# Second layer norm of the middle stages split between VectorE and GpSimd, attention one projection later

**Trace summary.** The page is one execution under the profiler, slowest core; times in us unless marked ns, Lnnn a source line. Parts: engine busy times, 40 slices in busy tenths (PEclk is TensorE's granted clock), DMA queues, the critical chain, the costliest instruction groups (busy, mean ns, idle before and its releaser), DMA issues.

```text
span 1661.0 us, 27414 instructions; the slowest of 8 cores (1638.8 to 1661.0 us)
## 1 busy us (share of the span) xinstructions
PE 1340.7 (81%) x8636; PEld 658.0 (40%) x8636; DVE 962.6 (58%) x1941; ACT 743.7 (45%) x1334; POOL 204.8 (12%) x255
## 2 busy tenths in 40 slices
PE   3466763568899799998798999888899998886994
PEld 2242442223344355443443444344344443432441
DVE  1341356434556488666674666656757675666744
ACT  1343232244574466434644544465355445534520
POOL 1120110101121000122210001213000021210001
PEclk9787665688899999999999999999999999987997
DMA  9999969977993533795234444753344442232441
GB/s 168 193 211 204 198 169 282 191 186 157 171 175 102 193 121 128 166 246 168 77 127 153 153 152 153 174 163 114 129 158 153 153 174 80 102 134 82 153 153 76
DMA packets 65437, 259.21 MB, mean 156 GB/s; under 512 B 8226, under 2 KB 29858, under 8 KB 41586
## 3 DMA queue, kind: packets, MB, share of 16 engines
q1 hardware_dynamic: 52482, 211.36, 37.9%
q0 software_dynamic: 12816, 46.11, 19.1%
HBM read 258.57 MB, written 60.45 MB: 192 GB/s over the span
## 4 chain that ended last, share of the span: by engine, by line
PE 53%; DMA 17%; DVE 13%; issue 8%; ACT 5%; POOL 2%; DVEq 1%; ACTq 0%; SPq 0%; POOLq 0%
PE pb L546 30%; PE pb L553 11%; PE pb L869 7%; DMA Wb<-W 6%; DMA sb_wbuf<-W 4%; DVE sb_stat L1129 2%; DMA sb_wbuf<-Wb 2%; DVE sb_S L1252 2%; DMA metakv<-sb_kv 1%; POOL sb_rs L1422 1%; DMA sb_xTb<-cwv 1%; ACT sb_tg L977 1%; ACT sb_xe L1006 1%; DMA ss_s0f<-s 1%; DMA hs<-ss_s0f 1%
## 5 line engine op out<-in xcount | busy, mean ns | idle before, releaser
L546 PE MATMUL pb<-sp_ke,sb_wbuf 128*128 128x512 bf16 x1408 | 314.4, 381 | 2.7 <-ACT sp_ke L1074 1.5
L546 PEld LDWEIGHTS pb<-sp_ke,sb_wbuf 128*128 128x128 bf16 x1408 | 136.4, 98 | 160.9 <-issue 7.4
L553 PE MATMUL pb<-sb_wbuf,sb_xTb 128*128 128x512 bf16 x576 | 144.0, 400 | 9.9 <-ACT sb_v_st L957 4.6
L553 PE MATMUL pb<-sb_wbuf,sp_xTb 128*128 128x512 bf16 x576 | 142.8, 397 | 9.7 <-DMA sb_wbuf<-Wb 9.2
L546 PE MATMUL pb<-sb_xTb,sb_wbuf 128*128 128x512 bf16 x448 | 108.2, 400 | 21.1 <-DMA sb_wbuf<-Wb 6.5
L1219 DVE TENSOR_TENSOR sb_xe<-sb_xe,sb_masks 128x512 bf16<-128x512 bf16 x136 | 62.2, 477 | 85.4 <-ACT sb_xe L1006 83.1
L977 ACT ACTIVATE sb_tg<-pb 128x512 f32<-128x512 f32 x108 | 63.8, 594 | 106.9 <-PE pb L553 104.0
L1091 ACT ACTIVATE sp_rg<-pb 128x512 f32<-128x512 f32 x88 | 52.6, 598 | 128.0 <-PE pb L546 128.0
L546 PE MATMUL pb<-sp_xTb,sb_wbuf 128*128 128x512 bf16 x448 | 103.1, 383 | 6.4 <-ACT sb_v_st L957 3.4
L869 PE MATMUL pb<-sb_wbuf,sb_xe 128*128 128x512 bf16 x448 | 98.3, 379 | 0.0
L546 PE MATMUL pb<-ss_xTw,sb_wbuf 128*128 128x256 bf16 (+1 forms) x288 | 43.1, 313 | 53.4 <-DMA sb_wbuf<-W 36.8
(11 more groups left out here) (261 smaller groups left out, 2237.3 us busy)
## 6 DMA issues: line engine op xcount, KB each, us to landing
sb_wbuf<-Wb SPq DMA_DIRECT2D x134, 1024.0 KB, 5.1
sb_wbuf<-W POOLq DMA_DIRECT2D x24, 1024.0 KB, 15.8
Wb<-sb_wbuf SPq DMA_DIRECT2D x24, 1024.0 KB, 12.8
Wb<-W POOLq DMA_DIRECT2D x11, 1024.0 KB, 13.0
sb_xe<-xtok SPq DMA_DIRECT2D x34, 256.0 KB, 5.8
y<-sp_x SPq DMA_DIRECT2D x16, 512.0 KB, 3.0
ss_s0f<-s SPq DMA_DIRECT2D x8, 512.0 KB, 5.4
ss_kTc<-s SPq DMA_DIRECT2D x8, 512.0 KB, 5.6
```

Source lines behind the costliest of these rows:

```text
L546: ins = pe.matmul(pb[b][:, 0:n], lhsT=w[:, k, c4 * 128:(c4 + 1) * 128], rhs=rhs(k), start=(k == 0), stop=(k == 7))
L553: ins = pe.matmul(pb[b][0:m, :], lhsT=lhs(k), rhs=w[:, k, :], start=(k == 0), stop=(k == 7))
```

**Old kernel.**

- time, median of 3: 1666.51 us
- profiled execution, its time: 1662.05 us
- its span, slowest core (core 7): 1661.0 us
- PE busy (matmuls): 1340.7 us, 81%
- DVE (VectorE) busy: 962.6 us, 58%
- ACT (ScalarE) busy: 743.7 us, 45%
- POOL (GpSimd) busy: 204.8 us, 12%
- mean granted TensorE clock, core 7: 0.905
- chain that ended last: PE 53%, DMA 17%, DVE 13%, issue 8%, ACT 5%, POOL 2%

**Computes.**

```python
z = x @ w_in                                   # q, k, v, hq, hf, hi, hg, ga, gb
o_attn = sliding_window_attention(q, k, v)     # window 128, 16 meta tokens, sinks
o_hg   = rms_norm(hgrn(hq, hf, hi)) * silu(hg) # gated linear recurrence
merged = sigmoid(ga) * o_attn + sigmoid(gb) * o_hg
x = layer_norm(ALPHA * x + merged @ w_out, ln1_g, ln1_b)
u, val = split(x @ w_up); h = gelu(causal_conv(u)) * val
x = layer_norm(ALPHA * x + h @ w_down, ln2_g, ln2_b)   # "ln2"
# layer_norm(x) = (x - mean) * rsqrt(var + 1e-5) * g + b, over 1024 columns
```

**Patch.** In the order, ln2 of a row becomes three steps, ln2s, ln2m and ln2, at three successive dense steps, and the list of attention and recurrence steps (`back`) gets an empty entry at its front, so that each of them comes one dense projection later. For stages 1 to 3, VectorE takes only the statistics of a row, at ln2s; GpSimd, at ln2, takes the reciprocal root, centers and scales the row, multiplies it by the gain and adds the bias. Stages 0 and 4 keep the VectorE passes, as separate steps.

```diff
         if st == 2:
-            put(0, ("ln2", 4))
+            put(0, ("ln2s", 4), ("ln2m", 4), ("ln2", 4))
+        back.insert(0, [])
         for n in range(max(len(dense), len(back))):
-            if st > 1 and n % 4 == 2 and n < 16:
-                put(st - 1, ("ln2", n // 4))
+            if st > 1 and n % 4 and n < 16:
+                put(st - 1, (("ln2s", "ln2m", "ln2")[n % 4 - 1], n // 4))
...
-    put(NST - 1, *[("ln2", j) for j in range(4)])
+    for j in range(4):
+        put(NST - 1, ("ln2s", j), ("ln2m", j), ("ln2", j))
...
-            def layer_norm(which, st, j, src, gi):
+            def ln_stats(which, st, j, src):
                 n = XTN[st, j] % 2
+                if which == "ln2" and 0 < st < NST - 1 and j > 1:
+                    dve.wait_ge(*G["ln_px"].at("c", st, j - 2))
+                elif which == "ln1" and st > 1 and j == 0:
+                    dve.wait_ge(*G["ln_px"].at("c", st - 1, 3))
                 for hh in range(2):
                     dve.bn_stats(out=stat6[n][:, hh, :], in_=src[:, hh * 512:(hh + 1) * 512]).then_inc(*G["ln_bn"].up(which, st, j, hh))
                 dve.wait_ge(*G["ln_bn"].at(which, st, j, 1))
                 dve.bn_aggr(out=mv[n][:], in_=stat6[n][:].rearrange("p a s -> p (a s)")).then_inc(*G["ln_mv"].up(which, st, j))
+
+            def ln_center(which, st, j, src, gi):
+                n = XTN[st, j] % 2
                 dve.wait_ge(*G["ln_mv"].at(which, st, j))
                 dve.scalar_tensor_tensor(out=src, in0=src, scalar=mv[n][:, 0:1], in1=lnp[:, gi, :], op0=ALU.subtract, op1=ALU.mult).then_inc(*G["ln_xg"].up(which, st, j))
+
+            def ln_scale(which, st, j, src, gi):
+                n = XTN[st, j] % 2
                 dve.wait_ge(*G["ln_xg"].at(which, st, j))
...
-                elif kind == "ln2":
+                elif kind == "ln2s":
                     j = s[1]
                     dve.wait_ge(*G["res2"].at(st, 1, j))
-                    layer_norm("ln2", st, j, t["x1"][:, row(st, j), :] if st else tga[:, :], 2)
+                    ln_stats("ln2", st, j, t["x1"][:, row(st, j), :] if st else tga[:, :])
+                elif kind in ("ln2m", "ln2") and 0 < st < NST - 1:
+                    return
...
                     rsqrt(rs[n][:], mv[n][:, 1:2], LN_EPS, "ln_rs", kind, st, j)
+                    if 0 < st < NST - 1:
+                        x1 = t["x1"][:, row(st, j), :]
+                        pool.wait_ge(*G["ln_rs"].at(kind, st, j))
+                        pool.tensor_scalar(out=x1, in0=x1, scalar1=mv[n][:, 0:1], scalar2=rs[n][:], op0=ALU.subtract, op1=ALU.mult).then_inc(*G["ln_px"].up("c", st, j))
+                        pool.wait_ge(*G["ln_px"].at("c", st, j))
+                        pool.tensor_tensor(out=x1, in0=x1, in1=lnp[:, 2, :], op=ALU.mult).then_inc(*G["ln_px"].up("g", st, j))
+                        pool.wait_ge(*G["ln_px"].at("g", st, j))
+                        pool.tensor_tensor(out=x1, in0=x1, in1=lnp[:, 3, :], op=ALU.add).then_inc(*G["ln_px"].up("b", st, j))
...
                 elif kind == "ln2":
                     j = s[1]
-                    sp.wait_ge(*G["ln2"].at(st, j))
+                    sp.wait_ge(*(G["ln_px"].at("b", st, j) if 0 < st < NST - 1 else G["ln2"].at(st, j)))
```

More of the change, by code:

```diff
@@ L1318, in output @@
                     dve.wait_ge(*G["res1"].at(st, j, 1))
-                    layer_norm("ln1", st, j, t["x1"][:, row(st, j), :], 0)
-                elif kind == "ln2":
+                    ln_stats("ln1", st, j, t["x1"][:, row(st, j), :])
+                    ln_center("ln1", st, j, t["x1"][:, row(st, j), :], 0)
+                    ln_scale("ln1", st, j, t["x1"][:, row(st, j), :], 0)
+                elif kind == "ln2s":
                     j = s[1]
                     dve.wait_ge(*G["res2"].at(st, 1, j))
-                    layer_norm("ln2", st, j, t["x1"][:, row(st, j), :] if st else tga[:, :], 2)
+                    ln_stats("ln2", st, j, t["x1"][:, row(st, j), :] if st else tga[:, :])
+                elif kind in ("ln2m", "ln2") and 0 < st < NST - 1:
+                    return
+                elif kind == "ln2m":
+                    ln_center("ln2", st, s[1], t["x1"][:, row(st, s[1]), :] if st else tga[:, :], 2)
+                elif kind == "ln2":
+                    ln_scale("ln2", st, s[1], t["x1"][:, row(st, s[1]), :] if st else tga[:, :], 2)
                 elif kind == "u":
@@ L1391, in dve_program @@
                     mix(st, s)
-                elif s[0] in ("mrg", "wo", "ln1", "ln2", "u", "val", "dn"):
+                elif s[0] in ("mrg", "wo", "ln1", "ln2s", "ln2m", "ln2", "u", "val", "dn"):
                     output(st, s)
```

**After the run.** Run time went down by 1.0%.

| time of the slowest core | before | changed |
|---|---|---|
| first measurement | 1667.17 us | 1647.64 and 1652.67 us |
| ratio, 95% interval | | 0.9895 [0.9859, 0.993] |
| second measurement | 1665.84 us | 1655.42 us |
| ratio, 95% interval | | 0.9939 [0.9901, 0.9977] |

The kernel became faster, by 1.05% in the first measurement and 0.61% in the second; the intervals overlap. Of the 1666.51 us of before, the first ratio makes 1649 us and the second 1656 us. Executions in which the cores of one die ran long at a lower granted clock are left out of every time here, two of the first measurement's four among them, and with them its profile. The diff moves lines: L1219 of before is L1231 now, L589 is L591, L553 is L555, and L610 is L612.

A forecast was written before the change was run, and what follows sets the result against it. It took the attention chain, held by VectorE's ln2, to stop TensorE in the mixers; 18 + 4 + 4 = 26 us less, 5 given back, leaves 21 us: 1646 us, between 1632 and 1663.

The forecast's parts named there:

- TensorE in the mixers waits behind VectorE's ln2 block: Mixers: a row's ln2 holds VectorE 5.2 us ahead of a mask, and TensorE then idles 2.33 us before the value matmuls.
- 18 of the 23.1 us of mask waits come back: Before the value matmuls in the mixers: 3.5 us less VectorE work ahead of a mask recovers 18 of 23.1 us idle.
- as predicted (4 us): At attention's start: the projection put ahead covers perhaps 4 of the 6.8 us waited for the end of `down`.
- 4 us for fewer slowed projections: TensorE projections after idles: one took 3.62 us, near twice the usual; fewer idles save 4 us more.
- 5 us back for masks and state updates slowed beside GpSimd: In the mixers, VectorE running beside busy GpSimd slows masks and state updates, giving back 5 us of the gain.
- 0.46 us: Extra time of a 512-column VectorE pass beside busy GpSimd: 1.10 us, against 0.64 for half a 1.28 us pass.
- the 26 us that the prediction counted before it gave 5 back: Gain from mask waits, attention's start and fewer slowed projections: 26 us less, before the loss beside GpSimd.
- The sum, 1646 us: Whole kernel: 21 us less after all terms, ending at 1646 us, between 1632 and 1663.
- The time ends near 1675 us if GpSimd slows VectorE in every pass: Rival, mixers: GpSimd's 120 us slow VectorE some 45 us, mostly before masks and state updates; slower overall given 0.09.
- GpSimd takes about 10 us a row, under the 15 us between rows, so it is off the path: GpSimd's ln2 in the mixers: 7.5 us a row, about 10 with the root, so its length does not count.

**Why the prediction was right in its result and wrong in its terms.**

The main cause of the gain: VectorE no longer holds the attention chain for 5.2 us at a time. With ln2 moved to GpSimd and attention left in place the kernel took 0.9885 [0.9865, 0.9904] of the time before. With ln2 left on VectorE but cut into three parts between masks, and attention one projection later, it took 0.9803 [0.9786, 0.9821], where the later start of attention alone gave 0.9976 [0.9963, 0.9989]. These last two do the same work on VectorE, 1627.6 and 1657.2 us on one chip, so it was not VectorE's load that held TensorE but the length of one uninterrupted piece.

Point by point:

- "TensorE in the mixers waits behind VectorE's ln2 block": right. In the mixers of stages 2 to 4, where this block had stood, 314 us became 297 us on the slowest core, and 314.5 became 288.8 us as the median of the eight cores.
- "18 of the 23.1 us of mask waits come back": wrong for the changed kernel, where TensorE waited 27.9 us for masks, more than before. The move to GpSimd alone did bring them down, to 7.8 us (7.8 to 14.0 over the cores); the later start of attention alone took them up, to 28.1 us, and both together gave 24.1 to 29.0. The gain stood in other waits behind VectorE: the wait for the recurrence state fell from 7.7 to 2.1 us, that of the first scores for the attention output that VectorE scales from 6.0 to 0.4 us, and that of the first scores for the end of `down` from 6.8 to 2.8 us, the last as predicted (4 us).
- "4 us for fewer slowed projections": not shown by itself. In the changed kernel a stop of 3.14 us still had a projection of 3.04 us behind it, where 1.89 is usual, and the granted clock, as the median of each die, went from 0.906 and 0.906 to 0.911 and 0.909.
- "5 us back for masks and state updates slowed beside GpSimd": mis-sized, and the form was wrong. The masks alone grew by 29.5 us of VectorE time, 62.2 to 91.7; the state updates (one input from PSUM) did not slow at all, 0.34 us each before and after. And a mask does not take 0.46 us longer: one that meets one of GpSimd's two-tensor passes of 2.35 us waits for its end. With those passes replaced by one-tensor passes of about the same length, which leaves gain and bias out, the kernel took 0.9823 [0.9788, 0.9857] of the time before, against 0.9939 [0.9901, 0.9977] for the changed kernel on the same chip. So the two-tensor passes cost some 1.2%, more than half of what the change could have brought.
- No term was given for what the later start of attention costs in stages 0 and 1. There is no layer norm on GpSimd there, yet their mixers went from 201.9 to 215.7 us (median of the cores), with the later start alone to 208.2 us, and with the move to GpSimd alone to 202.0 us. Part of it is a wait that only kernels with the later start show: in stage 1 GpSimd waits for a transfer before it can issue the next, its gate pass comes late, and TensorE stands up to 10.9 us. Where the rest goes was not worked out.
- So the 25.7 us won in stages 2 to 4, near the 26 us that the prediction counted before it gave 5 back, are in part other microseconds than it named, and some 14 us were lost where it did not look. The sum, 1646 us, came out near the 1649 and 1656 us of the two measured ratios because the wrong terms had opposite signs, which is luck.
- "The time ends near 1675 us if GpSimd slows VectorE in every pass": the strongest rival, right in kind and wrong in extent. `128x256` passes with one input from PSUM took 0.42 us in all 64 cases before and after; the passes that did grow read two tensors from SBUF.
- "GpSimd takes about 10 us a row, under the 15 us between rows, so it is off the path": right for TensorE in stages 2 to 4, with 3.80 + 2.38 + 2.35 = 8.5 us for the passes, against 7.5 estimated. It was close to being wrong. ScalarE did wait 2.3 to 2.5 us in each of these stages, on the slowest core, for GpSimd's first gates behind the last row. With three passes of 3.8 us that wait was 6.96 us in one place, TensorE waited 3.46 us behind it, and the kernel stayed at 0.9888 [0.9869, 0.9908] although the mask waits had fallen.

The trace of before had shown the stop, in a place that the prediction did not read: GpSimd's gate pass (L1476, which reads two tensors) beside a pair of masks, in the timeline of core 7. The pair took 1.83 us and ended 0.28 us after the pass; without it, a little later, 0.76:

```profile
1140.13 1.83 DVE L1219 TENSOR_TENSOR sb_xe<-sb_xe,sb_masks 128x512 bf16<-128x512 bf16 x2
1140.36 1.32 POOL L1476 TENSOR_TENSOR sp_gt<-sb_tg,sb_normgb 128x512 bf16<-128x512 f32 x1 [1.69 <-DVE sb_tg L1196]
...
1144.90 0.76 DVE L1219 TENSOR_TENSOR sb_xe<-sb_xe,sb_masks 128x512 bf16<-128x512 bf16 x2
```

The prediction had taken its 0.46 us from a pass of 1.10 us beside GpSimd's cast, a one-tensor pass, and so from the wrong pair.

The Trainium skill, page "SBUF — State Buffer", section "Who interferes with whom", says that a VectorE instruction with two SBUF inputs contends with a GpSimd instruction that reads SBUF, and that the one that issues second blocks fully until the first is done. The traces agree for GpSimd's two-tensor passes (4.99 us for a pair of masks that usually takes 0.91). They agree only in part for its one-tensor passes, which read SBUF as well: a pair beside one of 3.80 us took 0.92 us, and one that began just after the start of such a pass took 1.27 us, and in the mixers of stages 2 to 4 no pair beside one-tensor passes alone took over 1.77 us, in any of the four kernels that have them. Such a pair was held for a part of the pass, not to its end.

What stays open: why the masks that are blocked equally long cost TensorE 7.8 us where attention starts early and 27.9 us where it starts one projection later. The kernel with ln2 in three parts on VectorE was not run with attention in its old place; that is the next thing to try, since the move to GpSimd with attention there lost nothing in stages 0 and 1.

**What to carry to other kernels.**

On an in-order engine in a dependence chain, ask how long its longest uninterrupted piece is before asking how busy it is: here, cutting a 5.2 us piece in three gave 2.0% together with the later start of attention, and moving it to an idle engine 0.6% to 1.2%. Before moving work from VectorE to GpSimd, look in the trace of before for a VectorE pass with two SBUF inputs that overlaps a two-tensor pass of GpSimd, and count how often they will meet. Sum the stages that a change is not meant for as well: here they lost half of what the others won. An experiment that takes a conflict away must keep the length of the work the same, else it may open a new wait that hides the answer.

**What the hardware showed unexpectedly.**

- GpSimd's two-tensor pass over 128x1024 f32 (2.35 us) is shorter than its one-tensor pass with two scalars (3.80 us), but it stops VectorE's bf16 masks until its end; beside the longer one a pair of masks took 0.92 us in its middle and at most 1.77 us at its start.
- VectorE's passes with an input in PSUM were not touched: 0.42 us for 128x256 in every case, 0.34 us for the state update.
- An idle of 3.14 us of TensorE was followed by a projection at a mean granted clock of 0.60, 3.04 us for 1.89, so this stop cost about 1.2 us more than the wait shown.
